# Small constants in one transfer behind the second projection's weights, and own columns issued from the scalar engine's queue

### Which function is being tuned?

```python
h = rmsnorm(x, norm_pre_g)
u_c, z_c, q, k, v, z_a, g = split_cols(h @ w_in)
# convolution branch
a, b = split(u_c, 2)
c = depthwise_causal_conv(a * sigmoid(b), conv_w) + conv_b       # 31 taps
c = silu(layernorm(c, conv_ln_g, conv_ln_b)) * silu(z_c)
y_c = c @ w_conv_proj
# attention branch, 4 heads, two softmax maps each
lam = exp(sum(lambda_q1 * lambda_k1)) - exp(sum(lambda_q2 * lambda_k2)) + lambda_init
o = softmax(s1) @ v - lam * (softmax(s2) @ v)                    # ALiBi, block-causal mask
o = rmsnorm(o, subln_g) * (1 - lambda_init)
y_a = (o * silu(z_a)) @ w_attn_proj
mixed = sigmoid(g0) * y_c + sigmoid(g1) * y_a
y = x + rmsnorm(mixed @ w_out, norm_post_g)
```

### Which lines change?

Taps, convolution bias, layer norm gain and bias, and positions become one packed array `small`, loaded in one transfer. `small`, the lambdas and `sub_gain` are issued from SyncE's queue behind B's weights. `norm_g` and the first tile of own columns become one array, `own_first`; it and the other own columns are issued from ScalarE's queue. The dot products of the lambdas move behind the splits of B on VectorE. The rest of the diff lays out the same arrays on the host.

```diff
-    taps = fixed("taps", [P, CT, TAPS])
-    norm_g = fixed("norm_g", [P, KD])
-    position = fixed("position", [P, 2])
-    conv_bias = fixed("conv_bias", [P, CT])
-    ln_gain = fixed("ln_gain", [P, CT])
-    ln_bias = fixed("ln_bias", [P, CT])
+    small = fixed("small", [P, SMALL])
...
+    own_all = mem.at("own_all", values_at, [P, KD * (OWN_T + 1)])
+    norm_g, own_first = own_all[:, 0:KD], own_all[:, 0:KD + OWN_T]
+    own_raw = own_all[:, KD:].rearrange("p (k n) -> p k n", k=KD)
...
     @block.sync
         def load_first():
             for k in range(2):
                 part = slice(k * BANK, (k + 1) * BANK)
-                sp.dma_start(own_raw[:, k, :], dram["own_cols"][:, k, :])\
-                    .then_inc((first_own_loaded, own_loaded[0])[k], 16)
                 sp.dma_start(w_raw[0][:, part], dram["w_early"][CHUNKS * A_IN, :, part])\
                     .then_inc((first_w_loaded, w_loaded[0])[k], 16)
+        def load_constants():
+            sp.dma_start(lam_in[:, :, :], dram["lambdas"].to_broadcast((P, 4, HEAD_DIM))).then_inc(const_loaded, 16)
+            sp.dma_start(small[:, :], dram["small"]).then_inc(const_loaded, 16)
+            sp.dma_start(sub_gain[:, :], dram["sub_gain"].to_broadcast((P, P))).then_inc(const_loaded, 16)
...
-        sp.dma_start(norm_g[:, :], dram["norm_pre"]).then_inc(gain_loaded, 16)
         load_first()
         for j in range(1, CHUNKS):
-            load_own(j)
             load_stream(A_IN, (j,))
         for j in range(CHUNKS):
             load_b(j)
+        load_constants()
         load_stream(Z_CONV)
...
     @block.scalar
-        for dst, src in ((lam_in[:, :, :], dram["lambdas"].to_broadcast((P, 4, HEAD_DIM))),
-                         (taps[:, :, :], dram["conv_taps"]),
-                         (conv_bias[:, :], dram["conv_bias"]), (ln_gain[:, :], dram["ln_gain"]),
-                         (ln_bias[:, :], dram["ln_bias"]), (position[:, :], dram["position"]),
-                         (sub_gain[:, :], dram["sub_gain"].to_broadcast((P, P)))):
-            act.dma_start(dst, src).then_inc(const_loaded, 16)
+        act.dma_start(own_first, dram["own_first"]).then_inc(first_own_loaded, 16)
+        act.dma_start(own_raw[:, 1, :], dram["own_cols"][:, 1, :]).then_inc(own_loaded[0], 16)
+        for j in range(1, CHUNKS):
+            part = slice(2 * j, 2 * j + 2)
+            act.dma_start(own_raw[:, part, :], dram["own_cols"][:, part, :]).then_inc(own_loaded[j], 16)
         act.wait_ge(const_set, 1)
         nc.scalar.activation(coef[:, 0, :], ones[:, 0:2], ACT.Copy)
-        act.wait_ge(gain_loaded, 16)
...
     @block.gpsimd
-        pool.wait_ge(const_loaded, 16 * 7)
+        pool.wait_ge(const_loaded, 16 * 3)
...
     @block.vector
-        dve.wait_ge(const_loaded, 16 * 7)
-
+        for j in range(CHUNKS):
+            split_b(j)
+
+        dve.wait_ge(const_loaded, 16 * 3)
         for j in range(2):
             nc.vector.tensor_tensor_reduce(out=lam_prod[:, j, :], in0=lam_in[:, 2 * j, :], in1=lam_in[:, 2 * j + 1, :],
...
-        for j in range(CHUNKS):
-            split_b(j)
```

More of the change, by code:

```diff
@@ L51 @@
 EARLY_ROWS = 5
+SMALL = CT * (TAPS + 3) + 2
 def slope(head):
@@ L229, in program @@
     sub_gain = fixed("sub_gain", [P, P])
-    taps = fixed("taps", [P, CT, TAPS])
-    norm_g = fixed("norm_g", [P, KD])
-    position = fixed("position", [P, 2])
-    conv_bias = fixed("conv_bias", [P, CT])
-    ln_gain = fixed("ln_gain", [P, CT])
-    ln_bias = fixed("ln_bias", [P, CT])
+    small = fixed("small", [P, SMALL])
+    taps = small[:, 0:CT * TAPS].rearrange("p (c t) -> p c t", c=CT)
+    conv_bias, ln_gain, ln_bias = (small[:, CT * (TAPS + n):CT * (TAPS + n + 1)] for n in range(3))
+    position = small[:, SMALL - 2:SMALL]
     ln_stats = fixed("ln_stats", [P, OWN, 6])
@@ L315, in program @@
     diag = mem.at("diag", rx + 10 * KB, [P, HALO_TILES, HALO_ROWS])
-    own_raw = mem.at("own_raw", values_at, [P, KD, OWN_T])
-    squared_at = values_at + KD * OWN_T * 4
+    own_all = mem.at("own_all", values_at, [P, KD * (OWN_T + 1)])
+    norm_g, own_first = own_all[:, 0:KD], own_all[:, 0:KD + OWN_T]
+    own_raw = own_all[:, KD:].rearrange("p (k n) -> p k n", k=KD)
+    squared_at = values_at + 4 * KD * (OWN_T + 1)
     squared = [mem.at(f"squared{u}", squared_at + 2 * OWN_T * 4 * u, [P, 2, OWN_T]) for u in range(2)]
@@ L375, in program @@
     own_loaded = [sem(f"own_loaded{j}") for j in range(CHUNKS)]
-    gain_loaded = sem("gain_loaded")
     own_hi_ready, own_lo_ready = sem("own_hi_ready"), sem("own_lo_ready")
@@ L460, in _ @@
     def _(sp):
-        def load_own(j):
-            part = slice(2 * j, 2 * j + 2)
-            sp.dma_start(own_raw[:, part, :], dram["own_cols"][:, part, :]).then_inc(own_loaded[j], 16)
         def load_first():
@@ L680, in conv_swish @@
         def conv_swish():
-            act.wait_ge(const_loaded, 16 * 7)
+            act.wait_ge(const_loaded, 16 * 3)
             for i in range(OWN):
@@ L1860 @@
         "x_cols": np.ascontiguousarray(rows.reshape(TILES, P, KD, P).transpose(0, 3, 2, 1)).reshape(TILES, P, D_MODEL),
-        "norm_pre": columns(norm_pre_g),
         "norm_post": np.ascontiguousarray(norm_post_g),
-        "conv_taps": np.ascontiguousarray(conv_w[0].T.reshape(CT, P, TAPS).transpose(1, 0, 2)),
-        "conv_bias": columns(conv_b),
-        "ln_gain": columns(conv_ln_g),
-        "ln_bias": columns(conv_ln_b),
         "sub_gain": np.ascontiguousarray(subln_g),
@@ L1869 @@
     }
+    taps = np.ascontiguousarray(conv_w[0].T.reshape(CT, P, TAPS).transpose(1, 0, 2)).reshape(P, CT * TAPS)
     padded = np.concatenate([np.zeros((PAD, D_MODEL), rows.dtype), rows])
@@ L1877 @@
         chunk_end = (token // CHUNK + 1) * CHUNK
+        own_cols = np.ascontiguousarray(own.reshape(OWN_T, KD, P).transpose(2, 1, 0))
+        position = np.stack([token, chunk_end], axis=1).astype(np.float32)
         in_maps.append({
             **shared,
-            "own_cols": np.ascontiguousarray(own.reshape(OWN_T, KD, P).transpose(2, 1, 0)),
+            "own_cols": own_cols,
+            "own_first": np.ascontiguousarray(np.concatenate([columns(norm_pre_g), own_cols[:, 0, :]], axis=1)),
+            "small": np.ascontiguousarray(np.concatenate([taps, columns(conv_b), columns(conv_ln_g),
+                                                          columns(conv_ln_b), position], axis=1)),
             "own_rows": np.ascontiguousarray(np.stack([rows[first:first + P] for first in firsts])),
-            "position": np.ascontiguousarray(np.stack([token, chunk_end], axis=1).astype(np.float32)),
         })
```

### What did one profiled run look like?

The page is one execution under the profiler, slowest core; times in us unless marked ns, Lnnn a source line. Parts: engine busy times, 40 slices in busy tenths (PEclk is TensorE's granted clock), DMA queues, the critical chain, the costliest instruction groups (busy, mean ns, idle before and its releaser), DMA issues.

```text
span 425.8 us, 5432 instructions; the slowest of 8 cores (420.4 to 425.8 us)
## 1 busy us (share of the span) xinstructions
PE 400.6 (94%) x2052; PEld 337.2 (79%) x2052; DVE 270.8 (64%) x449; ACT 203.0 (48%) x307; POOL 84.4 (20%) x117
## 2 busy tenths in 40 slices
PE   1799999999999999999999999999999989997994
PEld 1799987888888888788878888888788778796783
DVE  1697977999967955525351264453278987958352
ACT  4576946616535433432930243333253886875111
POOL 0012202502000000204110031111110268554100
PEclk9999999999999999999999999999999999999999
DMA  7999844647637625722230442221202013276011
GB/s 170 280 331 330 272 149 132 212 152 199 195 129 223 227 67 151 261 86 95 99 99 2 128 169 99 99 96 47 104 2 99 2 47 113 92 226 238 30 49 49
DMA packets 18233, 59.06 MB, mean 139 GB/s; under 512 B 2720, under 2 KB 3232, under 8 KB 17952
## 3 DMA queue, kind: packets, MB, share of 16 engines
q1 hardware_dynamic: 17200, 58.45, 42.9%
q10 hardware_dynamic: 1008, 0.27, 0.7%
HBM read 54.52 MB, written 4.19 MB: 138 GB/s over the span
## 4 chain that ended last, share of the span: by engine, by line
PE 71%; DMA 9%; DVE 6%; ACT 5%; issue 5%; SPq 1%; POOL 1%; DVEq 0%; POOLq 0%; ACTq 0%
PE banks L1545 60%; PE banks L1618 3%; PE banks L1730 3%; PE banks L1574 3%; DMA w_raw<-w_early 2%; DMA conv_back<-conv_spill 2%; DMA rows_late<-x_rows 2%; DVE scores L1189 2%; DVE probs L1219 1%; PE banks L1750 1%; DMA x_raw<-x_cols 1%; DVE late_lo L1042 1%; DMA late_raw<-w_late 1%; ACT x_hi L656 1%; ACT conv_out L687 1%
## 5 line engine op out<-in xcount | busy, mean ns | idle before, releaser
L1545 PE MATMUL banks<-kv_hi,x_hi 128*128 128x512 f32 x256 | 100.9, 394 | 1.0 <-DVE x_lo L1042 1.0
L1545 PE MATMUL banks<-kv_lo,x_hi 128*128 128x512 f32 x256 | 99.8, 390 | 0.0
L1545 PE MATMUL banks<-kv_hi,x_lo 128*128 128x512 f32 x256 | 99.7, 389 | 0.0
L1545 PEld LDWEIGHTS banks<-kv_hi,x_hi 128*128 128x128 f32 x256 | 48.1, 188 | 10.9 <-DVE x_lo L1042 1.2
L1545 PEld LDWEIGHTS banks<-kv_lo,x_hi 128*128 128x128 f32 x256 | 48.1, 188 | 10.2
L1545 PEld LDWEIGHTS banks<-kv_hi,x_lo 128*128 128x128 f32 x256 | 48.1, 188 | 9.6
L1042 DVE TENSOR_TENSOR w_lo<-w_raw,w_hi 128x1024 fp32r<-128x1024 f32 x36 | 43.1, 1220 | 18.0 <-ACT w_hi L641 17.9
L641 ACT CAST w_hi<-w_raw 128x1024 fp32r<-128x1024 f32 x35 | 36.1, 1048 | 29.8 <-DMA w_raw<-w_early 29.7
L1122 DVE SCALAR_TENSOR_TENSOR conv_out<-conv_in,taps,conv_out 128x256 f32<-128x256 f32 x120 | 48.8, 477 | 0.0
L950 POOL TENSOR_SCALAR mean_sq<-ssq 128x1 f32<-128x1 f32 x16 | 10.4, 652 | 184.8 <-ACT rows_late L661 105.5
L706 ACT CAST keys<-banks 64x512 fp32r<-64x512 f32 x32 | 18.6, 582 | 56.2 <-PE banks L1618 55.8
(11 more groups left out here) (173 smaller groups left out, 700.0 us busy)
## 6 DMA issues: line engine op xcount, KB each, us to landing
w_raw<-w_early SPq DMA_DIRECT2D x35, 512.0 KB, 5.3
x_raw<-x_cols SPq DMA_DIRECT2D x16, 512.0 KB, 4.4
late_raw<-w_late SPq DMA_DIRECT2D x12, 512.0 KB, 4.6
rows_late<-x_rows SPq DMA_DIRECT2D x11, 512.0 KB, 5.3
kv_raw<-w_early SPq DMA_DIRECT2D x8, 512.0 KB, 15.3
rows_early<-x_rows SPq DMA_DIRECT2D x5, 512.0 KB, 5.4
b_raw<-w_early SPq DMA_DIRECT2D x4, 512.0 KB, 13.9
gate_spill<-gate_piece SPq DMA_DIRECT2D x4, 512.0 KB, 5.1
```

What stands on the lines that cost most here:

```text
L1545: done = nc.tensor.matmul(out, a, w, start=first and part == 0, stop=last and part == 2)
```

### How fast was the old version?

| what | value |
|---|---|
| time, median of 3 runs | 427.97 us (426.82 to 428.69) |
| time of the profiled execution | 427.6 us |
| its span on the slowest core (core 7) | 425.8 us |
| spans of the eight cores | 420.4 to 425.8 us |
| mean granted TensorE clock of the cores | 0.996 to 0.999 |
| TensorE busy (matmuls) | 400.6 us, 94% of the span |
| VectorE, ScalarE, GpSimd busy | 270.8, 203.0, 84.4 us |
| share of TensorE in the chain that ended last | 71% |
| share of DMA in that chain | 9% |
| DMA in all | 59.06 MB, mean 139 GB/s |

### What was expected?

The prediction took the first 28 us as bound by arriving data: 1.8 us from an earlier first matmul plus the 2.55 us hole made 4.3 us, net about 4 us after overdrawn slack, giving 424.0 us, range 421.6 to 426.4.

### What happened to the run time?

The edit saved 0.67% of the run time.

The changed kernel took 425.17 us (median of 10 runs) against 427.93 us before: ratio 0.9933, 95% interval 0.9913 to 0.9954, so it is faster by 0.5 to 0.9%. The sign and the range were right; 2.8 us came where about 4 us were expected. One of the ten executions after (469.01 us, its die of cores 4 to 7 at a granted clock of 0.83 to 0.89) and two of the ten before (455.08 and 473.88 us) were far slower than the rest, and the ratio leaves them out.

The account below looks back on a forecast made before the run.

Parts of the forecast that it names:

- The constants' early traffic costs some 3 us of DMA time: First loads: 1008 small constant packets held 5.1% of sixteen engines over 60 us, some 3 us of DMA time for 0.27 MB.
- Issuing own columns and weights side by side helps: Start: with both issued side by side, fewer issues and bytes stand ahead of the second chunk of weights; no separate size.
- The first matmul begins 1.8 us earlier: Kernel start: first loads land near 5 to 6 us, so the first matmul begins near 7 us instead of 8.79.
- The hole of 2.55 us before the second chunk closes: After the first pair: TensorE's 2.55 us idle should close, as the second chunk need come only some 3 us earlier.
- B's last chunk comes some 4 us earlier: B's last chunk, split at 27.05 us, must come about 4.3 us earlier; 3 us of DMA time nearly allow it.
- The slack at the spread of the root is used up: Lambda products and reciprocal root wait for constants: most of 1.4 us slack before TensorE used, a few tenths overdrawn.
- The feared wait of 6 us for the constants: Constants land late behind B's weights; TensorE waits 6 us or more at the root's spread: about 430 us; slower 0.04.
- What the start gives back is kept to the end: From 16.64 us TensorE works almost unbroken for over a hundred microseconds, so the start's gain should be kept.

### Why was the prediction right in its sign and too large in its size?

The main cause of the gain is the move of the constants out of the first microseconds. With own columns on SyncE's queue the kernel took 425.76 us with the constants behind B's weights and 429.28 us with the same three transfers first: ratios 0.9952 and 1.0034 to the kernel before, a difference of 0.8% or 3.5 us. The whole change took 425.17 us, ratio 0.9933, 2.8 us less than before. The prediction summed an earlier first matmul (1.8 us) and a closed hole before the second chunk of weights (2.55 us) and took off a few tenths: about 4 us.

- **The constants' early traffic costs some 3 us of DMA time: near in size (3.5 us of the kernel's time), wrong in what carries it, mostly the two copies of one row.** The prediction laid it to 1008 small packets. With the constants packed, their queue down to 432 packets, and issued first as before, the kernel took 429.28 us, no faster than before (428.40 us in the same call). With own columns on SyncE's queue and the packed constants alone early it took 426.02 us, with the two copies of one row to 128 partitions alone early 428.33 us, and of these two only the second had every core's first matmul at 8.5 us or later. From 6 to 8 us the eight cores moved 307 to 351 GB/s in the one and 103 to 157 in the other. The packet size is no explanation either: in the Trainium skill, page "DMA: Bandwidth & Descriptors", section Specifications, 512 B is the least transfer for line rate; the copies move 1,024 and 512 B per partition, so by that row alone they should not be slow; here the loads that ran beside them were.
- **Issuing own columns and weights side by side helps: not shown.** With the constants late, own columns on ScalarE's queue gave 425.17 us and on SyncE's queue 425.76 us; the intervals, 0.9913 to 0.9954 and 0.9933 to 0.9972, overlap. With the constants early and own columns on ScalarE's queue the kernel took 434.12 us, where the issues kept ScalarE from the first own columns until 9.24 us and the third pair of tiles waited 4.86 us for own columns issued beside B's weights.
- **The first matmul begins 1.8 us earlier: this is the step that failed.** It was met on four cores (6.0 to 6.3 us) and not on the other four (8.7 to 9.0 us), one of each pair; the slowest core went from 8.79 to 9.02 us, and the mean of the eight from 8.50 to 7.49 us. The second queue is what put the four back: with all own columns on SyncE's queue and the constants late, the first own columns landed 2.4 to 3.1 us after their issue on every core, and the first matmul came at 5.5 to 7.4 us, the two cores of a pair 0.9 to 1.7 us apart. With own columns on ScalarE's queue they landed after 3.9 to 4.4 us on four cores and 6.7 to 7.1 us on the four late ones, the first matmuls of a pair stood 2.5 to 2.8 us apart, and in the stretch from 2 to 4 us core 7 moved 256 GB/s and core 6 only 95. With the loads behind the first pair held back, the late cores began at 7.4 to 7.7 us: a part of the delay is the other loads' crowding. The Trainium skill, page "HBM Reference", section Specifications, says that the two cores of a pair share their memory's bandwidth, about 716 GB/s. Cores 6 and 7 moved 351 GB/s together in that stretch, so this limit alone does not explain the delay. Why one core of a pair comes behind is open.
- **The hole of 2.55 us before the second chunk closes: right, but it gave 1.53 us.** The second chunk's matmuls began at 15.11 instead of 16.64 us. The first pair of tiles started 0.23 us later and took 6.09 us instead of 5.30 (9.02 to 15.11, 8.79 to 14.09): 2.55 less 0.23 less 0.79 is 1.53. Of that pair's three groups of eight matmuls the first took 2.36 us instead of 2.46, the second 2.11 instead of 1.53, the third 1.62 instead of 1.31. The hole was also one core's: before, the other seven stood idle there for at most 0.56 us.
- **B's last chunk comes some 4 us earlier: nearly.** Its split began near 23.6 us (four splits stand from 20.77 to 24.66 us, and one takes 1.05 us) instead of 27.05, 3.4 us earlier.
- **The slack at the spread of the root is used up: wrong, and it cost nothing.** The diagonals were ready 3 us ahead of TensorE, which took them at 33.72 us; GpSimd made the three in 2.00 us, before in 3.05. The feared wait of 6 us for the constants did not come: the last of them landed about 26.8 us, while VectorE was busy with B's splits until 26.95 us.
- **A gain that was not foreseen.** Of the 3.6 us between the two profiled slowest cores, 1.6 had been won at the spread of the root (35.17 to 33.55 us by the timeline), and 3.3 us when the first scores began (306.88 to 303.59). So on the slowest core less than half came by the path that the prediction summed, and that the time fell well into the range owes something to luck. Before, the last tile of x reached core 7 4.93 us after its issue and TensorE waited 1.0 us for it; after, core 6 had no such wait:

```profile
PE banks L1545 <- DVE x_lo L1042: 1.0, 1, 1.0
```

That line is of the waits of TensorE before. Four cores had it before, at 0.7 to 1.6 us, one in each pair, and one (core 3) after. In three of the pairs the two cores now stand 2.7 us or more apart at the spread of the root, counted from each core's own start, and none of these six has it; the pair of core 3 stands 1.6 us apart. That transfers of a pair collide less when it is apart fits this, and so do the other traces: over the profiled executions of all eight kernels, each of the 25 pairs less than 2.4 us apart at the spread had such a wait (0.3 to 1.8 us) on one of its cores or both, and of the seven pairs 2.5 us or more apart one had it. No kernel was built to try it.

- **What the start gives back is kept to the end: right, by the mean of the cores.** The two slowest cores alone do not show it, the mean of the eight does in all seven kernels. The start of the matmul that spreads the root, mean of the eight cores of one profiled execution, against 34.12 us before, beside the change in time, worked out from the ratio and 427.93 us:

| kernel | spread of the root | time |
|---|---|---|
| the whole change | 2.50 us earlier | 2.9 us shorter |
| own columns back on SyncE's queue | 2.16 us earlier | 2.1 us shorter |
| that, and the packed transfer first | 1.70 us earlier | 1.7 us shorter |
| that (without the packed transfer), and the two copies first | 0.33 us later | 0.4 us longer |
| the same, and all three transfers first | 1.58 us later | 1.5 us longer |
| the whole change, loads behind the first pair held back | 2.53 us earlier | 3.2 us shorter |
| the whole change, constants early between the own columns | 6.77 us later | 6.2 us longer |

### What carries over to other kernels?

Look at what moves among the first loads, not at how many issues or packets there are: 0.2 MB that is copied from one row to 128 partitions cost about 2.4 us of a start that waits for data, by comparison with the same kernel that issues it behind the loads that TensorE waits for. Packing small loads brought no gain here, and a queue of loads on an engine that must compute first delayed that engine. Judge a start on all cores, and behind the first matmul: four cores gained 1.8 to 2.5 us at their first matmul, the other four between 0.6 gained and 0.7 lost, and it was the mean of the eight at the spread of the root that moved as the time did.

### What was not expected of the hardware?

- Two transfers that copy one row to all partitions slowed the loads beside them: with them among the first loads the DMA of the eight cores moved 103 to 157 GB/s from 6 to 8 us at a busy share of 0.59 to 0.75, without them 265 to 375 GB/s at 0.91 to 1.07. Why is open.
- One core of each pair (0/1, 2/3, 4/5, 6/7) is the slower one by 3.4 to 4.2 us in the two profiled executions, before (for instance 425.8 against 421.7 us) and after (422.2 against 418.0 us); which of the two it is changes from run to run.
- TensorE's first matmuls take longer although the granted clock stands at 1.00 in their stretch: the first three groups of eight took 2.57, 2.31 and 1.78 us, the fourth 1.33. TensorE had stood idle until 9.02 us, and 1.00 is the upper of the clock's two levels, 2.4 GHz. This is the timeline of core 6 after, and then its stretch from 9 to 11 us:

```profile
11.38 2.31 PE L1572 MATMUL banks<-own_lo,w_hi 128*128 128x316 f32 x8
...
13.49 1.78 PE L1572 MATMUL banks<-own_hi,w_lo 128*128 128x316 f32 x8
```

```profile
9.00:11.00 2.00, 1.98 (x7) 1.85 (x8) 1.42 (x2) 1.69 (x3) 0.00 (x0) 1.00 1.00 307
```
